# Expert stage of a decoder layer: tokens gathered for two experts at once from split rows, and expert biases held on chip and added by a selector product

## The diff under test

The gather is made for a pair of experts: half of it (four of the eight column blocks) in each of two expert bodies, with 128 slots (64 for each expert) as its columns. Its rows are the normalised rows split into a high and a low part of the type float32r, so each block of the gather has four products (two row tiles, two parts). `xg` has two sides, one for the current pair and one for the next. All gate and up biases are loaded once, during the attention stages, split into high and low parts on 128 partitions (32 experts, two column halves, two parts), and one product with a selector that VectorE makes for each expert adds them to both halves of a bank. GpSimd's loads for each expert are gone.

```diff
-C_PICK = C_SLOT + 2 * SLOTS
-C_SLOPE = C_PICK + 3 * SLOTS
+C_HALF = C_SLOT + 2 * SLOTS
+C_EXPERT = C_HALF + 2 * SLOTS
+C_SLOPE = C_EXPERT + E + 2
...
-    for r in range(3):
-        c[r, C_PICK + r * SLOTS:C_PICK + (r + 1) * SLOTS] = 1.0
+    p = np.arange(P)[:, None]
+    c[:, C_HALF:C_HALF + 2 * SLOTS] = (p // E) % 2 == np.arange(2 * SLOTS)[None, :] // SLOTS
+    c[:, C_EXPERT:C_EXPERT + E] = p % E == np.arange(E)[None, :]
...
-        xg = prob[:, 0:DC * SLOTS].rearrange("p (c s) -> p c s", c=DC)
-        pick = prob[:, DC * SLOTS:DC * SLOTS + TT * SLOTS].rearrange("p (a s) -> p a s", a=TT)
-        bias = [flat_v[:, u * D:(u + 1) * D] for u in range(2)]
+        xg = nc.alloc_sbuf_tensor_at("xg", [P, 2, DC, 2 * SLOTS], F32, offset=prob_at)
+        nh_hi = nc.alloc_sbuf_tensor_at("nh_hi", [P, TT, D], F32R, offset=v_at)
+        nh_lo = nc.alloc_sbuf_tensor_at("nh_lo", [P, TT, D], F32R, offset=kmT_at)
+        pick = nc.alloc_sbuf_tensor_at("pick", [P, TT, 2, SLOTS], F32R, offset=gates_at + f * 4)
+        bias_raw = ya[:, :, :].rearrange("p a n -> p (a n)").rearrange("p (u n) -> p u n", u=2)
+        bias_top = nc.alloc_sbuf_tensor_at("bias_top", [P, 2, 512], F32R, offset=probT_at)
+        bias = nc.alloc_sbuf_tensor_at("bias", [P, 2, 512], F32R, offset=ya_at)
+        bias_of = nc.alloc_sbuf_tensor_at("bias_of", [P, 2, 2 * SLOTS], F32R, offset=gc_at)
...
+            pool.wait_ge(s_yat, 1)
+            for part in range(2):
+                for half in range(2):
+                    rs = slice((2 * part + half) * E, (2 * part + half + 1) * E)
+                    for u, name in enumerate(("b_exp_gate", "b_exp_up")):
+                        pool.dma_start(bias_raw[rs, u, :], io[name][:, half * 512:(half + 1) * 512]).then_inc(s_bias, 16)
...
-            def load_bias(u, e):
-                for k, name in enumerate(("b_exp_gate", "b_exp_up")):
-                    pool.dma_start(bias[u][k:k + 1, :], io[name][bass.ds(e, 1), :]).then_inc(s_bias[u], 16)
-
-            for u in range(2):
-                load_bias(u, u)
-            with pool.Fori(1, E // 2) as i:
-                for u in range(2):
-                    pool.wait_ge(s_up, 2 * i + u - 1)
-                    load_bias(u, 2 * i + u)
...
-            def gather(count):
-
-                pe.wait_ge(s_pick, 2 * count)
-                for c in range(DC):
+            def gather(half):
+
+                for c in range(4):
+                    cs = slice((4 * half + c) * P, (4 * half + c + 1) * P)
                     for tt in range(TT):
-                        last = nc.tensor.matmul(bank(6, c * SLOTS, SLOTS), normed[:, tt, c * P:(c + 1) * P],
-                                                pick[:, tt, :], start=(tt == 0), stop=(tt == TT - 1))
+                        for part in (nh_hi, nh_lo):
+                            last = nc.tensor.matmul(bank(6, c * 2 * SLOTS, 2 * SLOTS), part[:, tt, cs],
+                                                    pick[:, tt, :, :], start=(tt == 0 and part is nh_hi),
+                                                    stop=(tt == TT - 1 and part is nh_lo))
                 last.then_inc(s_gat, 1)
...
-                for half in range(2 if row is not None else 0):
-                    nc.tensor.matmul(bank(b)[half * SLOTS:(half + 1) * SLOTS, :],
-                                     const[:, C_PICK + row * SLOTS:C_PICK + (row + 1) * SLOTS],
-                                     bias[w % 2][:, half * 512:(half + 1) * 512], start=True, stop=False)
+                if row is not None:
+                    nc.tensor.matmul(bank(b), bias_of[:, w % 2, :], bias[:, row, :],
+                                     start=True, stop=False, skip_group_check=True)
...
-            def expert_body(w, fours, count, gathers):
-                pe.wait_ge(s_xg, gathers)
-                pe.wait_ge(s_bias[w % 2], 64 * fours + 32 * (w // 2 + 1))
+            def expert_body(w, fours, count, gathers, picks, bias_ofs):
+                us = slice(w % 2 * SLOTS, (w % 2 + 1) * SLOTS)
+                pe.wait_ge(s_xg, gathers - w % 2)
+                pe.wait_ge(s_bias_of, bias_ofs)
                 pe.wait_ge(s_sprT, count)
-                wide(4, 0, w, fours, lambda part, j: xg[:, 4 * part + j, :], 0).then_inc(s_gate, 1)
-                gather(gathers + 1)
-                wide(5, 2, w, fours, lambda part, j: xg[:, 4 * part + j, :], 1).then_inc(s_up, 1)
+                wide(4, 0, w, fours, lambda part, j: xg[:, w // 2, 4 * part + j, us], 0).then_inc(s_gate, 1)
+                pe.wait_ge(s_pick, picks)
+                gather(w % 2)
+                wide(5, 2, w, fours, lambda part, j: xg[:, w // 2, 4 * part + j, us], 1).then_inc(s_up, 1)
                 pe.wait_ge(s_ysb, count)
...
+            pe.wait_ge(s_nhi, TT)
+            pe.wait_ge(s_nlo, TT)
+            pe.wait_ge(s_pick, 1)
+            gather(0)
+            pe.wait_ge(s_xg, 1)
             gather(1)
...
+                act.wait_ge(s_nrm, 3 * TT + tt + 1)
+                nc.scalar.copy(nh_hi[:, tt, :], normed[:, tt, :]).then_inc(s_nhi, 1)
...
+            dve.wait_ge(s_bias, 16 * 8)
+            nc.vector.tensor_copy(bias_top[64:128, :, :], bias_raw[64:128, :, :]).then_inc(s_bias_top, 1)
+            nc.vector.tensor_copy(bias[0:64, :, :], bias_raw[0:64, :, :]).then_inc(s_bias_split, 1)
+            dve.wait_ge(s_bias_top, 1)
+            nc.vector.tensor_tensor(bias[64:128, :, :], bias_raw[64:128, :, :], bias_top[64:128, :, :].bitcast(F32),
+                                    ALU.subtract).then_inc(s_bias_split, 1)
...
-            def picks(e):
-
-                for tt in range(TT):
-                    nc.vector.tensor_scalar(pick[:, tt, :], slots1, place[:, tt, bass.ds(e, 1)], None, ALU.is_equal)\
-                        .then_inc(s_pick, 1)
+            def picks(pair):
+
+                nc.vector.tensor_tensor(
+                    pick[:, :, :, :],
+                    slots1.rearrange("p (a e s) -> p a e s", a=1, e=1).to_broadcast([P, TT, 2, SLOTS]),
+                    place[:, :, bass.ds(2 * pair, 2)].rearrange("p a (e s) -> p a e s", s=1).to_broadcast([P, TT, 2, SLOTS]),
+                    ALU.is_equal).then_inc(s_pick, 1)
+
+            def bias_selector(e, u):
+
+                nc.vector.tensor_scalar(bias_of[:, u, :], const[:, C_HALF:C_HALF + 2 * SLOTS],
+                                        const[:, bass.ds(C_EXPERT + e, 1)], None, ALU.mult).then_inc(s_bias_of, 1)
...
+                dve.wait_ge(s_nhi, tt + 1)
+                nc.vector.tensor_tensor(nh_lo[:, tt, :], normed[:, tt, :], nh_hi[:, tt, :].bitcast(F32), ALU.subtract)\
+                    .then_inc(s_nlo, 1)
...
-            def take_gathered(gathers):
+            def take_gathered(gathers, side, half):
+                cs = slice(4 * half, 4 * half + 4)
                 dve.wait_ge(s_gat, gathers)
-                nc.vector.tensor_tensor(xg[:, :, :], bank(6).rearrange("p (c s) -> p c s", c=DC),
-                                        g_moe[:, :].rearrange("p (c o) -> p c o", o=1).to_broadcast([P, DC, SLOTS]),
+                nc.vector.tensor_tensor(xg[:, side, cs, :], bank(6).rearrange("p (c s) -> p c s", c=4),
+                                        g_moe[:, cs].rearrange("p (c o) -> p c o", o=1).to_broadcast([P, 4, 2 * SLOTS]),
                                         ALU.mult).then_inc(s_xg, 1)
 
-            def expert_body(e, count, gathers):
-                picks(e + 1)
+            def expert_body(e, w, count, gathers):
                 dve.wait_ge(s_sprt, count)
                 spreads(e)
                 dve.wait_ge(s_gate, count)
+                bias_selector(e + 1, (w + 1) % 2)
                 nc.vector.tensor_scalar(act_g, bank(4), LIMIT, None, ALU.min).then_inc(s_g, 1)
                 dve.wait_ge(s_sig, count)
                 nc.vector.tensor_tensor(act_s, act_g, act_s, ALU.mult)
@@ -1276,25 +1312,36 @@
                 dve.wait_ge(s_lin, count)
                 nc.vector.scalar_tensor_tensor(out=hdn, in0=act_l, scalar=1.0, in1=act_s, op0=ALU.add, op1=ALU.mult)\
                     .then_inc(s_hdn, 1)
-                take_gathered(gathers + 1)
-
-            take_gathered(1)
-            with dve.Fori(0, E // 2) as i:
-                for u in range(2):
-                    expert_body(2 * i + u, 2 * i + u + 1, 2 * i + u + 1)
+                take_gathered(gathers, 1 - w // 2, w % 2)
+
+            def first_pair(gathers):
+                bias_selector(0, 0)
+                take_gathered(gathers + 1, 0, 0)
+                take_gathered(gathers + 2, 0, 1)
+                picks(1)
+
+            first_pair(0)
+            with dve.Fori(0, E // 4) as i:
+                for w in range(4):
+                    expert_body(4 * i + w, w, 4 * i + w + 1, 4 * i + w + 3)
+                    if w % 2:
+                        picks(2 * i + w // 2 + 2)
```

(50 more changed lines are left out.)

## The program it belongs to

```python
def rms_norm(x, g):
    return x * rsqrt(mean(x * x, axis=-1, keepdims=True) + EPS) * g

def moe_ffn(u, router_w, router_b, w_eg, b_eg, w_eu, b_eu, w_ed, b_ed):     # u: [256, 1024]
    logits = u @ router_w + router_b
    top_logit, top_idx = lax.top_k(logits, TOP_K)                            # 4 of 32 experts
    top_w = softmax(top_logit)
    ...
    def expert_block(args):
        xblk, e = args
        gate = minimum(xblk @ w_eg[e] + b_eg[e], 7.0)
        lin = clip(xblk @ w_eu[e] + b_eu[e], -7.0, 7.0)
        hdn = gate * sigmoid(1.702 * gate) * (lin + 1.0)
        return hdn @ w_ed[e] + b_ed[e]
    ...                                                                      # weighted sum per token

def reference(...):
    h = x
    h = h + hybrid_mixer(rms_norm(h, norm_mix), ...)
    h = h + memory_cross_attention(rms_norm(h, norm_cross), rms_norm(mem, norm_mem), ...)
    h = h + moe_ffn(rms_norm(h, norm_moe), router_w, router_b, w_exp_gate, b_exp_gate, ...)
    return rms_norm(h, norm_final)
```

## Baseline

| | before |
|---|---|
| time, median of 3 runs | 1407.37 us (1407.06 to 1407.73) |
| the profiled execution | span 1405.5 us |
| PE busy | 1344.5 us, 96% of the span |
| DVE busy | 366.1 us, 26% |
| ACT busy | 287.0 us, 20% |
| HBM read | 465.53 MB, mean 332 GB/s over the span |

### Its profile

How to read it: one execution, slowest core, us unless ns; L and a number is a source line. 1 busy time by engine, 2 the same in 40 slices (tenths; PEclk the granted TensorE clock), 3 DMA queues, 4 the chain that set the end, 5 groups by cost and what they waited for, 6 DMA issues and landing times.

```text
span 1405.5 us, 19071 instructions
## 1 busy us (share of the span) xinstructions
PE 1344.5 (96%) x7965; PEld 784.6 (56%) x7965; DVE 366.1 (26%) x598; ACT 287.0 (20%) x418; POOL 46.1 (3%) x88
## 2 busy tenths in 40 slices
PE   6999999999989999999999999999999999999996
PEld 6999999999854444344444344444444444344442
DVE  4445665577431111121111121111121111111111
ACT  4445455454510101010110000100010110001101
POOL 0000000000020000000000000000000000000000
PEclk9999999999978999999999999999999999999998
DMA  9554443475736999999999999999999999999960
GB/s 329 184 181 146 150 129 123 140 237 211 298 140 243 410 421 417 426 420 419 418 419 421 423 419 413 422 420 420 421 418 413 420 422 421 422 418 412 423 271 31
DMA packets 87266, 467.02 MB, mean 332 GB/s; under 512 B 6500, under 2 KB 60068, under 8 KB 62660
## 3 DMA queue, kind: packets, MB, share of 16 engines
q1 hardware_dynamic: 84980, 465.67, 82.3%
q0 software_dynamic: 2112, 0.40, 0.1%
q10 hardware_dynamic: 144, 0.52, 0.1%
HBM read 465.53 MB, written 1.05 MB: 332 GB/s over the span
## 4 chain that ended last, share of the span: by engine, by line
PE 90%; DVE 5%; issue 2%; ACT 2%; DVEq 0%; DMA 0%; ACTq 0%
PE ps L698 48%; PE ps L492 21%; PE ps L682 9%; PE ps L690 4%; PE ps L728 2%; DVE gates L1274 2%; DVE prob L1261 2%; ACT gates L951 1%; PE ps L527 1%; PE ps L645 1%; PE ps L578 1%; PE ps L508 1%; PE ps L467 1%; PE ps L519 1%; PE ps L664 1%
## 5 line engine op out<-in xcount | busy, mean ns | idle before, releaser
L698 PE MATMUL ps<-ring,prob 128*64 128x512 f32 x1536 | 340.5, 592 | 0.0
L698 PEld LDWEIGHTS ps<-ring,prob 128*64 128x64 f32 x1536 | 111.0, 137 | 218.6 <-issue 218.6
L492 PE MATMUL ps<-xT_hi,cut 128*128 128x256 f32 x1024 | 187.9, 283 | 4.1 <-DVE xT_lo L1018 4.1
L698 PE MATMUL ps<-ring,gates 128*64 128x512 f32 x768 | 171.5, 595 | 11.0 <-ACT gates L951 11.0
L492 PEld LDWEIGHTS ps<-xT_hi,cut 128*128 128x128 f32 x1024 | 159.4, 189 | 4.5 <-ACT cut L811 4.5
L1026 DVE TENSOR_TENSOR cut<-ring,cut 128x1024 fp32r<-128x1024 f32 x108 | 128.0, 1227 | 74.0 <-ACT cut L811 73.8
L1270 DVE TENSOR_SCALAR gates<-ps 128x512 f32<-128x512 f32 x32 | 22.1, 692 | 460.4 <-PE ps L698 460.4
L682 PEld LDWEIGHTS ps<-prob,qk 128*128 128x128 f32 x1056 | 122.8, 195 | 27.2 <-issue 26.0
L682 PE MATMUL ps<-prob,qk 128*128 128x64 f32 x1056 | 127.4, 280 | 1.1 <-DVE prob L1201 1.1
L492 PE MATMUL ps<-xT_lo,cut 128*128 128x256 f32 x512 | 127.6, 282 | 0.0
L811 ACT CAST cut<-ring 128x1024 fp32r<-128x1024 f32 x108 | 107.8, 1048 | 82.2 <-PE ps L492 79.4
(11 more groups left out here) (194 smaller groups left out, 1135.4 us busy)
## 6 DMA issues: line engine op xcount, KB each, us to landing
ring<-in_w_exp_gate SPq DMA_DIRECT2D x48, 2048.0 KB, 8.7
ring<-in_w_exp_up SPq DMA_DIRECT2D x48, 2048.0 KB, 10.9
ring<-in_w_exp_down SPq DMA_DIRECT2D x48, 2048.0 KB, 9.3
ring<-in_w_in SPq DMA_DIRECT2D x30, 1024.0 KB, 5.3
qk<-in_w_exp_gate SPq DMA_DIRECT2D x8, 2048.0 KB, 7.3
slot<-in_w_exp_gate SPq DMA_DIRECT2D x8, 2048.0 KB, 8.8
qk<-in_w_exp_up SPq DMA_DIRECT2D x8, 2048.0 KB, 9.5
slot<-in_w_exp_up SPq DMA_DIRECT2D x8, 2048.0 KB, 11.0
```

Of the source, the lines that this page charges most:

```text
L492: last = nc.tensor.matmul(bank(b, j * T, T), s_, m_, start=(c == 0 and wp + xp == 0), stop=(c == DC - 1 and wp == 1))
L698: last = nc.tensor.matmul(bank(b)[half * SLOTS:(half + 1) * SLOTS, :], w0(part, j), rows(s)[:, j, half * 512:(half + 1) * 512], start=(row ...
```

## A guess before measuring

The prediction took TensorE to bound the kernel before, at 30.0 us per expert, and the weight transfers after, at 29.3 us. Its terms, 1407.4 - 22 - 24 + 3 - 4, gave near 1360 us, range 1347 to 1384.

## Timing with the edit

The kernel now needs 3.3% less time.

| | before | after |
|---|---|---|
| time, median of 4 runs | 1407.37 us | 1359.43 us (1358.61 to 1361.22) |
| ratio after / before | | 0.9669, 95% interval 0.9657 to 0.9681 |
| span of the profiled execution | 1405.5 us | 1359.3 us |
| TensorE busy | 1344.5 us, 96% | 1269.2 us, 93% |
| HBM read, mean rate over the span | 332 GB/s | 343 GB/s |

What follows compares the result with a forecast made beforehand.

Steps and rivals of the forecast that it cites:

- TensorE sets the pace before, although the transfer engines show a busy share of 1.00: Expert stage, kernel before: TensorE takes 30.0 us per expert, never waits for a weight; last weight lands 29 us early.
- What TensorE saves: Per expert: gather 3.71 to 2.6-3.2 us, each bias product about 0.3 us; TensorE's work falls about 2 us, to 28 us.
- The floor: Expert stage after: transfers set the pace, 12.58 MB at 430 GB/s, 29.3 us per expert; 22 us come off.
- The prediction's other case: Expert stage: transfers can't exceed 421 GB/s, so only the lead is gained, giving 1387 us; no chance of its own given.
- The lead is used up: End of the expert stage: the 29 us between last weight's landing and use shrinks to some 5 us, gaining 24 us.
- The start: Start of the kernel: the splits and one more gather with its copy add about 3 us.
- The sum: Whole kernel: 1407.4 - 22 - 24 + 3 - 4, near 1360 us.
- the refill term: First experts of the stage: quicker refill of the weight slots gives back 4 us.
- The way to the other side: Gather: a 128-column split-type matmul costs 0.32 us, gather 5.1 us, kernel about 1414 us; chance of slower 0.03.

## Review

### Why the prediction was right, and which of its terms were off

The main cause of the gain: TensorE set the pace of the expert stage, and the change takes 2.7 us of its work out of every expert (30.0 to 27.3 us in the chain of waits). The weight transfers catch that at 29.4 us per expert, and the kernel ends at 1359.4 us instead of 1407.4 us. Without that floor it would be 1319.2 us: so much was measured with the down-weight transfers cut to half their bytes from the fifth expert on.

- **TensorE sets the pace before, although the transfer engines show a busy share of 1.00.** Right, and shown. The kernel before, with its down-weight transfers cut to half their bytes, took 1406.0 us against 1406.1 us, while the rate fell from 420 GB/s to between 334 and 377 GB/s. What told it ahead was the lead: the last weight landed 29 us before its use, and no wait of TensorE's named a transfer.
- **What TensorE saves.** The direction was right, the size was not. The prediction put the split gather at 2.6 to 3.2 us per expert, from a cost of 0.16 to 0.2 us for one instruction; it measured 1.93 us, 0.12 us for one. The price came from a wrong reading of the projections, 256 columns in the same split type: it divided the busy time of one group, 187.9 us, by its 1024 instructions. These alternate and overlap with instructions of another group, so that the busy times of the groups count the same time twice. All of TensorE's instructions on the line of the projections together, in the kernel before from 60 to 260 us, were busy 167.01 us / 1383 = 0.12 us each (the row under this list), and 16 x 0.12 us is the 1.93 us measured. The prediction put the two bias products at 0.3 us each; they measured 0.43 + 0.29 us, while the weight products behind them grew by 0.15 us each. The round became 27.3 us and not 28. This error cost the forecast nearly nothing, since either value lies below the floor of the transfers; that it fell where it did no harm is luck.
- **The floor.** The prediction put it at 29.3 us per expert, from 430 GB/s; measured are 428 to 429 GB/s and 29.4 us. The prediction's other case, that the transfers can't exceed 421 GB/s and only the lead is gained (1387 us), didn't come: 421 GB/s was what TensorE asked for and not their limit.
- **The lead is used up.** The lead is the time between the landing of the last weight and its use. Right: 29 us before, 2 to 3 us after, where 5 were forecast. In the chain the first weight that TensorE waits for lands at 762 us, 11 to 12 experts into the stage, where 29 us / (29.4 - 27.3 us) gives 14.
- **The start.** The forecast of 3 us more for the splits and the extra gather failed: the first bias product starts at 425.4 us, where it was at 426.8 us, and the first down product at 448.6 us, where it was at 451.8 us. No split stands in the chain of waits, the two half gathers take 2.99 + 3.68 us where the one whole gather took 6.28 us, both partly at the lower clock, and the router product behind the new copies took 5.57 us instead of 7.04 us, in a stretch (400 to 410 us) with a granted clock of 0.87 instead of 0.67. Why the clock was higher there, no run shows.
- **The sum.** The terms add up to 47 us and the last down product came 45.9 us earlier, but its parts differ. The last landing moved from 1357.7 us to about 1338 us, 20 us; the prediction's terms for it (22 for the rate, 4 for the quicker refill of the slots, less 3 for the start) make 23. The lead gave 26 us where 24 were forecast. From 410 to 500 us the transfers ran at 335 instead of 317 GB/s, 1.6 MB more or some 4 us' worth, as the refill term had it; so the rate gave 16 us after that and not 22. The misses partly cancel: that 1360 us was met within 1 us is partly luck.
- **The way to the other side**, a gather instruction of 0.32 us, didn't come: it measured 0.12 us.
- **What the prediction didn't see** is how the two parts divide the gain. With the pair gather alone the kernel took 1371.1 us, with the held biases alone 1376.8 us: 35 and 29 us, together 64, of which the whole has 48. Both draw on one reserve: the distance of TensorE's pace from the transfers' (30.0 - 29.4 us for each of 31 experts) and the lead of 29 us, together 48 us. And on top of the gather, the biases bring nothing through TensorE: the kernel after with GpSimd's small loads put back, read by nothing, took 1370.9 us, the same as the gather alone. Their 11.5 us come from the two 4 KB loads per expert that are gone. With these loads the late round is 29.8 us instead of 29.4 us, and one of the 16 transfer engines still works for 8 to 10 us at the end (a busy share of 0.06, 25 GB/s) when the others are done; with the pair gather and twice the loads the round is 30.3 us and the time 1384.5 us. So one engine falls behind, and TensorE gets its last weights only with that engine's share. At TensorE's pace the loads cost nothing that was seen: with the held biases alone they are gone too, and the round fell by 0.86 us, which the bias products (1.15 us less) and the weight products behind them (0.30 us more) account for. They begin to cost where the transfers set the pace.

Window of the kernel before, instructions of the projections' line only (us, busy of PE, PEld, PEclk, DMA share, GB/s):

```profile
60.00:260.00 200.00, 167.01 (x1383) 163.67 (x1381) 1.00 0.46 149
```

The trace has no names for the transfer engines, so which one is held back, and whether by the bytes or by the way GpSimd's transfers are issued, stays open. The Trainium skill, "DMA: Bandwidth & Descriptors", section "Queues, rings and completion order", says that each transfer engine works round robin through the queues that have work for it. Its section "Why a DMA increments its semaphore by 16 and not by 1" says that the engines of a transfer finish independently and that all data have landed only once every one of them has reported. The thin tail at a sixteenth of the rate fits both. The same page, "Latency and other measured facts", says that two of the 16 engines are usually slower than the others in traces, and gives GpSimd's descriptor rings as a best guess at the cause. The last 8 us of the tail here are one engine wide, and no run names that engine.

### What to carry to other kernels

A busy share of 1.00 on the transfer engines doesn't say that they set the pace: ask how long before its use a weight lands and whether the consumer ever waits for it, and if in doubt cut bytes and see whether the time moves. Where two resources run within 2 to 3% of each other (30.0 and 29.4 us here), price a saving on one only down to the floor of the other, plus the lead that the buffers hold. Once transfers set the pace, small loads on another queue may no longer be free: two loads of 4 KB per expert cost 11.5 us here, on a kernel of 1359 us. The mean rate didn't show it; the round of an expert and the end of the last transfer did. And don't price an instruction by a group's busy time over its count where other groups run between its instructions: take all of them in one stretch.

### What the runs showed of the hardware

- A gather instruction with 128x128 weights took 3.71 us / 32 = 0.116 us with 64 columns of float32 and 1.93 us / 16 = 0.121 us with 128 columns of float32r, and the projections with 256 columns of float32r 0.121 us too: from 64 to 256 columns the number of columns hardly counts. The Trainium skill, "TensorE: Matmul & The Clock Gate", section "LDWEIGHTS (loading the stationary operand)", estimates a weight load by its columns, 128 / 1.2 = 107 ns; the spacing of the instructions is near it, at 116 to 121 ns, though the profile shows 192 ns (median) for one weight load, as these overlap. The split type also needs one instruction for each product where float32 shows two, so the gather of an expert went from 32 to 16 instructions.
- Weight transfers of 2 MB kept up 427 to 429 GB/s on one core in every window of 100 us from 500 to 1300 us, with landing times of 34 to 35 us when the queue was full and 8 to 11 us when TensorE set the pace. The rate of the two cases differs by 2%, the landing time by a factor of 3 to 4, so the landing time tells the two cases apart much more clearly.
- Each 4 KB load from GpSimd cost the late rounds some 0.2 us: with two per expert the round grew from 29.4 to 29.8 us, with four to 30.3 us. Over the whole kernel it was 11.5 us / 64 = 0.18 us for each load, and another 13.4 us / 64 = 0.21 us for each of the second 64.
